# Two one-hot look-up products moved to the start of every expert step, and the TensorE loop rolled up, in a two-layer attention and mixture-of-experts trunk on one Trainium2 core

## The chip, the core and the metric

The kernel runs on one of the eight cores of a Trainium2 chip. A core has TensorE (matrix products, "PE" in the profile, with its weight loads in a row of their own, "PEld"), VectorE ("DVE"), ScalarE ("ACT"), GpSimd ("POOL") and SyncE ("SP", here the issuer of nearly all DMAs). The metric is the device time of one execution in microseconds, median of the runs. The engines run their own instruction streams and wait for each other by semaphores, which this kernel sets by hand.

## The reference

Two layers over 256 tokens of 1024 values. Each layer is a mixer (three token mixers and gates, one projection of 1024 to 6656 columns) and a mixture of experts; the change touches the experts alone:

```
scores = sigmoid(x @ router_w)                       # 256 tokens x 64 experts
idx, w = best 8 experts of each token, w scaled to sum 2.5
for each expert e:
    xe = the tokens routed to e
    h  = xe @ w_gate_up[e]                           # 1024 -> 512
    h  = silu(h[:, :256]) * h[:, 256:]
    y[tokens of e] += (h @ w_down[e]) * weight       # 256 -> 1024
y += shared expert;  x = LayerNorm(alpha * x + y)
```

All arithmetic is float32. The weights of the 64 experts are 6.3 MB for every two experts and are read once in each layer.

## The kernel before

An expert gets 56 of 64 slots. One **step** works on a pair of experts, and 32 steps make a layer. Two steps (an even and an odd one) share one **group** of four experts, number `m` in the code; the step is number `n`.

A step on TensorE is `pair_step` (L1463). In order: the *up* products (L1476, 16 of them, for each of 8 slices of the contraction one per expert, the two experts side by side in the two column halves of the array, 56 columns each); a quarter of the *gather* of the next group (L1432, it picks the tokens of four experts with a one-hot matrix, 8 products); half of the *combine* of the step before (L1457, 4 products that add expert results to the tokens); two transposes (L1488); another quarter of the gather; the second half of the combine; and the *down* products (L1500, 8 of them, again the two experts side by side, 64 columns each). Everything but up and down uses all 128 columns of the array. The last quarter of a gather, in odd steps, is followed by four small **picks** (L1440): the one-hot matrix as weights, times `picks`, 6 columns that hold the gate weights and token numbers of this group. Their result in `bank_t` gives for each slot its gate and its token, for both steps of the group.

VectorE takes that result at the end of the odd step (`picked`, L1151): three small reads of `bank_t` into `gate_s` and `token_s` (two columns each), then the one-hot matrix of the group after (`slots`, L984, which writes the single `onehot`) and `picks` (`gates`, L991). Within a step (`pair_step`, L1166) VectorE multiplies the activated half by gate and up half (L1171), copies the transposed result (L1174), makes `onehot_t` for the combine (L1178) and the low parts of the result (`y_lo`, L1182). ScalarE applies the activation (L728), copies the gathered tokens (L718) and the high parts `y_hi` (L738). SyncE reloads one of three weight slots as soon as its up and its down products are done.

The order of the work on every engine is the order in which the code is written. VectorE, ScalarE and SyncE run steps 2 to 25 in a hardware loop (`Fori`, on VectorE and ScalarE two rounds of twelve steps), and steps 26 to 29 in a second one. TensorE has steps 2 to 25 written out (L1520, a Python loop) and a hardware loop for steps 26 to 29 alone (L1526).

Of the kernel before, what the change touches and what calls it, by code (L numbers as in the profile page):

```python
# [23 lines left out]
F32R = mybir.dt.float32r  # L24
BF16 = mybir.dt.bfloat16
I32 = mybir.dt.int32
ALU = mybir.AluOpType
ACT = mybir.ActivationFunctionType
AX = mybir.AxisListType.X

P = 128
# [3 lines left out]
TT = S // P  # L35
# [6 lines left out]
FE = 256  # L42
KF = FE // P
SLOTS = 64
USED = 56
# [94 lines left out]
def build(nc, x, w_in, rel_bias, pool_w, pool_scale, lambda_q1, lambda_k1, lambda_q2, lambda_k2, subln_g,  # L140
# [3 lines left out]
    with ExitStack() as ctx:  # L144
        def sb(name, shape, dt=F32):
            return ctx.enter_context(nc.sbuf_tensor(name, shape, dt))
# [15 lines left out]
        ones_b = sb("ones_b", [P, P], BF16)  # L162
        gate_s = sb("gate_s", [P, 2])
        eps = sb("eps", [P, 2])
# [21 lines left out]
        picks = sb("picks", [P, TT, 2, 6], F32R)  # L186
        token_s = sb("token_s", [P, 2])
        onehot = sb("onehot", [P, TT, 2 * P], F32R)
        xe_odd = sb("xe_odd", [P, KD, 4 * USED])
        onehot_t = sb("onehot_t", [P, S], F32R)  # L190
# [87 lines left out]
        def const(name):  # L278
            a, b = CONST[name]
            return cst[:, a:b]  # L280
# [485 lines left out]
        def _(dve):  # L766
# [216 lines left out]

            def slots(col):  # L984

                iota = const("iota").unsqueeze(1).unsqueeze(1).to_broadcast([P, TT, 4, SLOTS])
                rank = slot_of[:, :, bass.ds(col, 4)].unsqueeze(3).to_broadcast([P, TT, 4, SLOTS])
                v.tensor_tensor(onehot[:].rearrange("p t (e c) -> p t e c", e=4), rank, iota,  # L988
                                ALU.is_equal).then_inc(s_ready, 1)
# [8 lines left out]
            for l in range(L):  # L998
                for task in PLAN:
# [144 lines left out]
                    if task == ("rank", 0, 0):  # L1144
                        ranks(l)
                        slots(0)
                        gating(l)
                        gates(0)
                        later_rounds(l)

                def picked(m, group, behind=True):  # L1151

                    dve.wait_ge(slots_turned, m + 1)
                    if behind:

                        dve.wait_ge(onehot_t_ready, 2 * m)
                    got = bank_t[:, 0:12].rearrange("p (u n) -> p u n", u=2)
                    for e in range(2):
                        rows = slice(SLOTS * e, SLOTS * e + SLOTS)
                        v.tensor_reduce(gate_s[rows, :], got[rows, :, 2 * e:2 * e + 2], AX, ALU.add).then_inc(gate_s_ready, 1)  # L1160
                    v.tensor_copy(token_s[:], got[:, :, 4]).then_inc(gate_s_ready, 1)

                    slots(4 * (group + 1))
                    gates(4 * ((group + 1) & (HALVES - 1)))

                def pair_step(n, m, odd, combined_before, following=None):  # L1166

                    bank_up, bank_other = (bank_even, bank_odd)[::-1 if odd else 1]
                    dve.wait_ge(gate_s_ready, 3 * m + 3)
                    dve.wait_ge(silu_ready, n + 1)  # L1170
                    v.scalar_tensor_tensor(out=hid[:], in0=hid[:], scalar=gate_s[:, odd:odd + 1], in1=bank_up[:, FE:2 * FE],  # L1171
                                           op0=ALU.mult, op1=ALU.mult).then_inc(hid_ready, 1)
                    dve.wait_ge(hid_turned, n + 1)
                    v.tensor_copy(hid_t[:], bank_up[:, 0:FE].rearrange("p (k n) -> p k n", k=KF)).then_inc(hid_t_ready, 1)  # L1174
                    if combined_before is not None:

                        dve.wait_ge(combined, combined_before)
                    v.tensor_scalar(onehot_t[:], const("tokens"), token_s[:, odd:odd + 1], None, ALU.is_equal).then_inc(onehot_t_ready, 1)  # L1178
                    for h in range(2):
                        dve.wait_ge(y_hi_ready, 2 * n + h + 1)  # L1180
                        part = slice(512 * h, 512 * h + 512)
                        v.tensor_tensor(y_lo[:, part], (bank_other, bank_up)[h][:], y_hi[:, part].bitcast(F32),  # L1182
                                        ALU.subtract).then_inc(y_ready, 1)
                    if following is not None:
                        picked(m + 1, following)

                picked(start, 0, behind=l > 0)
                for n in range(2):
                    pair_step(2 * start + n, start, n, 2 * start - l + 1 if n else None, 1 if n else None)
                with dve.Fori(0, LONG) as i:  # L1190
                    for u in range(TWELVE):
                        n = 2 * start + TWELVE * i + 2 + u
                        following = TWELVE // 2 * i + 2 + u // 2
                        pair_step(n, start + following - 1, u % 2, n - l, following if u % 2 else None)
                more = more_rounds(dve, l)
                with dve.Fori(0, short_loops(more)) as i:
                    for u in range(4):
                        n = 2 * start + 4 * i + SHORT_FROM + u
                        following = 2 * i + SHORT_FROM // 2 + 1 + u // 2
                        pair_step(n, start + following - 1, u % 2, n - l, following if u % 2 else None)  # L1200
                start = start + more * HALVES + HALVES
                for u in range(2):
                    n = 2 * start - 2 + u
                    pair_step(n, start - 1, u, n - l)
                    if u == 0 and l + 1 < L:
                        for c in range(WBUFS):
                            split_low(l + 1, c)
# [10 lines left out]
        def _(pe):  # L1218
# [54 lines left out]
            for l in range(L):  # L1273
# [145 lines left out]

                def gather(m, q):  # L1420

                    if q == 0:
                        pe.wait_ge(s_ready, m + 1 + l)
                    if q:

                        pe.wait_ge(xe_ready, 4 * m + q)
                    for c in range(2):
                        k = 2 * q + c
                        for t in range(TT):
                            for part in (xg_hi, xg_lo):  # L1430
                                picked = onehot[:, t, :].rearrange("p (e s) -> p e s", e=4)[:, :, 0:USED]
                                ins = mm(bank_gather[:, 4 * USED * c:4 * USED * c + 4 * USED], part[:, t, k, :], picked,  # L1432
                                         start=(t == 0 and part is xg_hi), stop=(t == TT - 1 and part is xg_lo))
                    ins.then_inc(gathered, 1)
                    if q == 3:

                        pe.wait_ge(gates_ready, 2 * (m + l) + 2)
                        for u in range(2):
                            for t in range(TT):
                                ins = mm(bank_t[:, 6 * u:6 * u + 6], onehot[:, t, P * u:P * u + P], picks[:, t, u, :],  # L1440
                                         start=(t == 0), stop=(t == TT - 1))
                        ins.then_inc(slots_turned, 1)

# [19 lines left out]
                def pair_step(n, m, half, first, odd, slot, loads, last=False):  # L1463

                    bank_up, bank_other = (bank_even, bank_odd)[::-1 if odd else 1]
                    pe.wait_ge(gu_in[slot], (32 if slot == 2 else 16) * loads)
                    if not first:
# [11 lines left out]
                    if not last:  # L1479
                        gather(m + 1, 2 * odd)  # L1480
                    if not first:

                        pe.wait_ge(y_ready, 2 * n)
                        pe.wait_ge(onehot_t_ready, n)
                        combine(0)
# [4 lines left out]
                    if not last:  # L1490
                        gather(m + 1, 2 * odd + 1)
                    if not first:
# [17 lines left out]
                for q in range(4):  # L1510
                    gather(start, q)
                    if q == 0:
                        pe.wait_ge(sh_ready, l + 1)
                    ins = down_shared(q // 2, q % 2)
# [3 lines left out]
                for n in range(2):  # L1518
                    pair_step(2 * start + n, start, 0, n == 0, n, n, loads_before(l, shorts, n) + 1)
                for i in range(LONG):  # L1520
                    for u in range(TWELVE):
                        slot = (2 + u) % 3
                        pair_step(2 * start + TWELVE * i + 2 + u, start + TWELVE // 2 * i + 1 + u // 2, (1 + u // 2) % 2, False,
                                  u % 2, slot, loads_before(l, shorts, slot) + TWELVE // 3 * i + (2 + u) // 3 + 1)
# [83 lines left out]
```

## Time and profile before

| | |
|---|---|
| median of 3 runs | 1536.01 us (1533.79 to 1540.48) |
| the profiled execution | 1533.79 us, of which the span is 1532.0 us |
| PE busy | 1489.3 us, 97% of the span |
| DVE, ACT, POOL busy | 36%, 27%, 2% |
| granted TensorE clock, mean | 0.994 of full |
| read from HBM | 494.05 MB |

The expert steps of the two layers lie from about 290 to 758 us and from about 1048 to 1516 us of the span. The chain of waits is the profile's account of what ended last, followed back; each of its rows is a start, a length and a kind of instruction. A matmul of float32 operands that is not in the rounded form stands as two records, so the 16 up products are 32 records and the 8 down products 16.

### The profile page before, as it was taken

How to read it: one execution, taken by the hardware profiler on the slowest of the kernel's cores; microseconds unless marked ns; L12 is line 12 of the kernel's file. 1: busy time of each engine (PE TensorE's matmuls, PEld its weight loads, DVE VectorE, ACT ScalarE, POOL GpSimd, SP SyncE). 2: the span in 40 equal slices, each digit the busy share in tenths (PEclk: the TensorE clock that was granted, in tenths of full speed). 3: DMA queues.
4: the chain of work that ended last, by engine and by line, in shares of the span. 5: the costliest groups of instructions: out<-in, count | busy, mean ns of one | idle time of the engine just before them, and what ended most of it. 6: DMA issues, size and time to landing. Idle time of an engine off the chain costs nothing.

```text
span 1532.0 us, 21722 instructions
## 1 busy us (share of the span) xinstructions
PE 1489.3 (97%) x8898; PEld 932.3 (61%) x8898; DVE 555.3 (36%) x990; ACT 407.3 (27%) x655; POOL 34.6 (2%) x30
## 2 busy tenths in 40 slices
PE   7999999999999999999899999999999999999996
PEld 7899995544444444444398999875444444444442
DVE  4567743422212222221545678352222222222124
ACT  4546521111111111111236445221111111111111
POOL 0111000000000000000001110000000000000000
PEclk9999999999999999999999999999999999999998
DMA  8544449699999999999634444587999999997992
GB/s 305 181 141 162 164 171 419 248 428 431 430 428 430 428 430 429 405 411 425 235 111 149 155 156 162 206 355 303 432 428 429 431 428 431 428 430 294 420 424 89
DMA packets 79768, 496.42 MB, mean 324 GB/s; under 512 B 6080, under 2 KB 11456, under 8 KB 46656
## 3 DMA queue, kind: packets, MB, share of 16 engines
q1 hardware_dynamic: 77392, 491.44, 78.4%
q10 hardware_dynamic: 2288, 3.67, 0.7%
q8 instruction: 71, 1.16, 0.3%
q14 instruction: 17, 0.14, 0.0%
HBM read 494.05 MB, written 1.05 MB: 323 GB/s over the span
## 4 chain that ended last, share of the span: by engine, by line
PE 95%; DVE 2%; ACT 2%; issue 0%; DMA 0%; SPq 0%; DVEq 0%
PE bank L1476 28%; PE bank L1318 18%; PE bank L1500 15%; PE bank L1432 8%; PE bank L1457 8%; PE bank L1388 5%; PE bank L1286 4%; PE bank L1247 2%; PE bank L1268 2%; PE bank L1488 1%; ACT w_hi L609 1%; PE bank L1448 1%; PE bank L1330 1%; PE bank L1440 1%; PE bank L1356 0%; PE bank L1236 0%
## 5 line engine op out<-in xcount | busy, mean ns | idle before, releaser
L1318 PE MATMUL bank<-x_hi,w_hi 128*128 128x256 f32 x704 | 201.9, 287 | 1.9 <-ACT arena L668 1.9
L1318 PE MATMUL bank<-x_hi,w_lo 128*128 128x256 f32 x704 | 199.2, 283 | 0.0
L1318 PE MATMUL bank<-x_lo,w_hi 128*128 128x256 f32 x704 | 199.2, 283 | 0.0
L804 DVE TENSOR_TENSOR w_lo<-ring_w,w_hi 128x2048 fp32r<-128x2048 f32 x63 | 144.0, 2288 | 70.1 <-ACT w_hi L609 70.0
L1182 DVE TENSOR_TENSOR y_lo<-bank,y_hi 128x512 fp32r<-128x512 f32 x128 | 88.5, 692 | 204.6 <-ACT y_hi L738 204.6
L1171 DVE SCALAR_TENSOR_TENSOR hid<-hid,gate_s,bank 128x256 f32<-128x256 f32 x64 | 30.8, 481 | 344.4 <-ACT hid L728 344.4
L1318 PEld LDWEIGHTS bank<-x_hi,w_hi 128*128 128x128 f32 x704 | 135.0, 192 | 5.8 <-ACT arena L668 2.7
L1432 PE MATMUL bank<-onehot,xg_hi 128*128 128x224 f32 x512 | 133.8, 300 | 4.3 <-DVE onehot L988 4.0
L738 ACT CAST y_hi<-bank 128x512 fp32r<-128x512 f32 x128 | 74.9, 585 | 233.4 <-PE bank L1500 233.4
L1318 PEld LDWEIGHTS bank<-x_lo,w_hi 128*128 128x128 f32 x704 | 135.0, 192 | 0.1
L1318 PEld LDWEIGHTS bank<-x_hi,w_lo 128*128 128x128 f32 x704 | 135.0, 192 | 0.0
L728 ACT ACTIVATE hid<-bank 128x256 f32<-128x256 f32 x64 | 24.5, 383 | 404.9 <-PE bank L1476 404.9
L1432 PEld LDWEIGHTS bank<-onehot,xg_hi 128*128 128x128 f32 x512 | 98.3, 192 | 55.4 <-issue 52.7
L609 ACT CAST w_hi<-ring_w 128x2048 fp32r<-128x2048 f32 x64 | 121.5, 1900 | 39.5 <-PE bank L1388 28.8
L1432 PE MATMUL bank<-onehot,xg_lo 128*128 128x224 f32 x512 | 120.9, 274 | 0.0
L1457 PE MATMUL bank<-y_hi,onehot_t 128*128 128x512 f32 x256 | 104.9, 410 | 2.8 <-DVE y_lo L1182 2.8
L1457 PE MATMUL bank<-y_lo,onehot_t 128*128 128x512 f32 x256 | 101.0, 395 | 0.0
L1432 PEld LDWEIGHTS bank<-onehot,xg_lo 128*128 128x128 f32 x512 | 98.1, 192 | 1.4 <-issue 1.4
L1500 PE MATMUL bank<-arena,hid_t 128*64 128x512 f32 x384 | 87.7, 598 | 0.0
L1500 PE MATMUL bank<-dn_a,hid_t 128*64 128x512 f32 x384 | 87.7, 598 | 0.0
L1476 PE MATMUL bank<-gu_a,arena 128*56 128x512 f32 x384 | 84.5, 593 | 0.0
L1476 PE MATMUL bank<-gu_a,xe_odd 128*56 128x512 f32 x384 | 84.4, 592 | 0.0
(197 smaller groups left out, 2001.4 us busy)
## 6 DMA issues: line engine op xcount, KB each, us to landing
gu_a<-in_expert_w_gate_up SPq DMA_DIRECT2D x24, 4096.0 KB, 16.4
arena<-in_expert_w_gate_up SPq DMA_DIRECT2D x24, 4096.0 KB, 16.8
ring_w<-in_expert_w_gate_up SPq DMA_DIRECT2D x32, 2048.0 KB, 12.3
ring_w<-in_w_in SPq DMA_DIRECT2D x25, 2048.0 KB, 8.3
dn_a<-in_expert_w_down SPq DMA_DIRECT2D x24, 2048.0 KB, 13.8
arena<-in_expert_w_down SPq DMA_DIRECT2D x24, 2048.0 KB, 13.7
dn_c<-in_expert_w_down SPq DMA_DIRECT2D x16, 2048.0 KB, 13.9
ring_w<-in_w_out SPq DMA_DIRECT2D x4, 2048.0 KB, 8.0
```

The lines of the kernel that those rows point to most:

```text
L609: nc.scalar.copy(chunk_part(w_hi, n), chunk_in(n)).then_inc(w_hi_ready, 1)
L738: nc.scalar.copy(y_hi[:, 512 * h:512 * h + 512], (bank_other, bank_up)[h][:]).then_inc(y_hi_ready, 1)
L804: v.tensor_tensor(chunk_part(w_lo, n), chunk_in(n), chunk_part(w_hi, n).bitcast(F32), ALU.subtract).then_inc(w_lo_ready, 1)
L1171: v.scalar_tensor_tensor(out=hid[:], in0=hid[:], scalar=gate_s[:, odd:odd + 1], in1=bank_up[:, FE:2 * FE], op0=ALU.mult, op1=ALU.mult).the ...
L1182: v.tensor_tensor(y_lo[:, part], (bank_other, bank_up)[h][:], y_hi[:, part].bitcast(F32), ALU.subtract).then_inc(y_ready, 1)
L1286: ins = mm(acc[t][h][:], merged[:, k, P * t:P * t + P], slot_of_block(n, KD)[:, k, :], start=(k == 0), stop=(k == KD - 1))
L1318: ins = mm(b[:, S * c:S * c + S], lhs, rhs, start=(k == 0 and a + w == 0), stop=(k == KD - 1 and a == 1))
L1388: ins = mm(b[:, S * c:S * c + S], w_parts[a][:, k, cols], (y_hi_of, y_lo_of)[w][i][:, k, :], start=(k == 0 and a + w == 0), stop=(k == KW ...
L1432: ins = mm(bank_gather[:, 4 * USED * c:4 * USED * c + 4 * USED], part[:, t, k, :], picked, start=(t == 0 and part is xg_hi), stop=(t == TT ...
L1457: ins = mm(acc[t][half][:], onehot_t[:, P * t:P * t + P], part[:, 512 * half:512 * half + 512], start=False, stop=True, skip_group_check=True)
L1476: ins = mm(bank_up[SLOTS * e:SLOTS * e + USED, :], xe_t[half][:, k, c:c + USED], gu[slot][:, e, k, :], start=(k == 0), stop=(k == KD - 1))
L1500: ins = mm((bank_other, bank_up)[h][SLOTS * e:SLOTS * e + SLOTS, :], hid_t[:, k, SLOTS * e:SLOTS * e + SLOTS], dn[slot][:, e, k, 512 * h:5 ...
```

## The change

The four picks after the last gather quarter go away. Instead each step begins with two picks for its own pair of experts (`cols`, half of the one-hot matrix), ahead of its up products. The result in `bank_t` is 6 columns and serves one step. VectorE reads it in each step: three small reads per step into one-column `gate_s` and `token_s`, where it had three per two steps; the making of the one-hot matrix two groups ahead and of the next `picks` moves from the end of an odd step to just behind these reads in the odd step. `onehot` gets a second half, so that the new matrix does not overwrite the one that picks and gather still use. Steps 2 to 25 on TensorE become a hardware loop of two rounds of twelve steps.

```diff
-        onehot = sb("onehot", [P, TT, 2 * P], F32R)
+        onehot = sb("onehot", [P, 2, TT, 2 * P], F32R)
...
                         later_rounds(l)
+                        slots(4, 1)
...
-                def picked(m, group, behind=True):
-
-                    dve.wait_ge(slots_turned, m + 1)
-                    if behind:
-
-                        dve.wait_ge(onehot_t_ready, 2 * m)
-                    got = bank_t[:, 0:12].rearrange("p (u n) -> p u n", u=2)
+                def pair_step(n, odd, combined_before, following=None, half=0):
+
+                    bank_up, bank_other = (bank_even, bank_odd)[::-1 if odd else 1]
+                    dve.wait_ge(slots_turned, n + 1)
                     for e in range(2):
                         rows = slice(SLOTS * e, SLOTS * e + SLOTS)
-                        v.tensor_reduce(gate_s[rows, :], got[rows, :, 2 * e:2 * e + 2], AX, ALU.add).then_inc(gate_s_ready, 1)
-                    v.tensor_copy(token_s[:], got[:, :, 4]).then_inc(gate_s_ready, 1)
-
-                    slots(4 * (group + 1))
-                    gates(4 * ((group + 1) & (HALVES - 1)))
...
+                        v.tensor_reduce(gate_s[rows, :], bank_t[rows, 2 * e:2 * e + 2], AX, ALU.add).then_inc(gate_s_ready, 1)
+                    v.tensor_copy(token_s[:], bank_t[:, 4:5]).then_inc(gate_s_ready, 1)
+                    if following is not None:
+
+                        slots(4 * (following + 1), half)
+                        gates(4 * (following & (HALVES - 1)))
+                    dve.wait_ge(gate_s_ready, 3 * n + 3)
...
                     ins.then_inc(gathered, 1)
-                    if q == 3:
-
-                        pe.wait_ge(gates_ready, 2 * (m + l) + 2)
-                        for u in range(2):
-                            for t in range(TT):
-                                ins = mm(bank_t[:, 6 * u:6 * u + 6], onehot[:, t, P * u:P * u + P], picks[:, t, u, :],
-                                         start=(t == 0), stop=(t == TT - 1))
-                        ins.then_inc(slots_turned, 1)
...
+                    cols = slice(P * odd, P * odd + P)
+
+                    pe.wait_ge(gates_ready, 2 * m + 2)
+                    if not first:
+                        pe.wait_ge(onehot_t_ready, n)
+                    for t in range(TT):
+                        ins = mm(bank_t[:, 0:6], onehot[:, half, t, cols], picks[:, t, odd, :], start=(t == 0), stop=(t == TT - 1))
+                    ins.then_inc(slots_turned, 1)
+
                     pe.wait_ge(gu_in[slot], (32 if slot == 2 else 16) * loads)
...
                         pe.wait_ge(y_ready, 2 * n)
-                        pe.wait_ge(onehot_t_ready, n)
                         combine(0)
...
-                for i in range(LONG):
+                with pe.Fori(0, LONG) as i:
```

TensorE before, around the end of step 1 and the start of step 2 of layer 0; `dn`/`arena,hid_t` are the down products, `xe_odd` (the gathered tokens) the up products:

```order
L1432 MATMUL bank<-onehot,xg_lo 128x224
L1440 MATMUL bank<-picks,onehot 128x6 x4
L1457 MATMUL bank<-y_hi,onehot_t 128x512
L1457 MATMUL bank<-y_lo,onehot_t 128x512
L1457 MATMUL bank<-y_hi,onehot_t 128x512
L1457 MATMUL bank<-y_lo,onehot_t 128x512
L1500 MATMUL bank<-arena,hid_t 64x512 x8
L1476 MATMUL bank<-ring_w,xe_odd 56x512 x16
```

The same place after the change (ISA rows are waits on a register's value):

```order
L1439 MATMUL bank<-y_lo,onehot_t 128x512
L1490 MATMUL bank<-arena,hid_t 64x512 x8
L1510 UNCONDITIONAL_BRANCH
L1510 ISA
L1452 ISA
L1454 MATMUL bank<-picks,onehot 128x6 x2
L1457 ISA
L1460 ISA
L1464 ISA
L1467 MATMUL bank<-ring_w,xe_odd 56x512 x4
```

The picks stood between two full-width products; two of them now stand between the down products of one step and the up products of the next, which were neighbours.

VectorE before, at the end of layer 0: the last two rows of step 30, the splitting of the next layer's first weights (`w_lo`), and the start of step 31:

```order
L1180 REGISTER_ALU
L1182 TENSOR_TENSOR y_lo<-bank,y_hi 128x512
L804 TENSOR_TENSOR w_lo_54<-ring_w,w_hi_51 128x2048
L804 TENSOR_TENSOR w_lo_55<-ring_w,w_hi_52 128x2048
L804 TENSOR_TENSOR w_lo_56<-ring_w,w_hi_53 128x2048
L1171 SCALAR_TENSOR_TENSOR hid<-hid,gate_s,bank 128x256
```

And after the change:

```order
L1175 REGISTER_ALU
L1177 TENSOR_TENSOR y_lo<-bank,y_hi 128x512
L804 TENSOR_TENSOR w_lo_54<-ring_w,w_hi_51 128x2048
L804 TENSOR_TENSOR w_lo_55<-ring_w,w_hi_52 128x2048
L804 TENSOR_TENSOR w_lo_56<-ring_w,w_hi_53 128x2048
L1158 TENSOR_REDUCE gate_s<-bank 64x1 x2
L1159 COPY token_s<-bank 128x1
L1164 ISA
L1166 SCALAR_TENSOR_TENSOR hid<-hid,gate_s,bank 128x256
```

The three small reads of step 31 now stand between the splitting and the gated product.

## Rows read from the trace of the kernel before

**Rows 1.** The page: busy time, share of the span, instructions.
```profile
PE 1489.3 (97%) x8898; PEld 932.3 (61%) x8898; DVE 555.3 (36%) x990; ACT 407.3 (27%) x655; POOL 34.6 (2%) x30
```

**Rows 2.** Waits of SyncE's queue, whole span: us in total, times, longest.
```profile
SPq L502 <- PE bank L1500: 405.8, 58, 7.6
SPq L498 <- PE bank L1476: 370.1, 58, 21.2
```

**Rows 3.** Busy time by stretch: us; PE, PEld, DVE, ACT, POOL; clock, DMA share, GB/s.
```profile
320.00:600.00 280.00, 280.00 (x1446) 130.67 (x1444) 61.38 (x154) 49.77 (x95) 0.00 (x0) 1.00 1.01 429
1050.00:1400.00 350.00, 349.80 (x1808) 164.07 (x1806) 74.52 (x185) 62.30 (x119) 0.00 (x0) 1.00 1.00 426
```

**Rows 4.** Chain of waits, an odd step and the next: start us, us, what.
```profile
509.87 6.87 PE bank L1476 x32
516.74 1.09 PE bank L1432 x8
...
518.99 0.89 PE bank L1432 x8
519.88 0.35 PE bank L1440 x4
520.22 1.03 PE bank L1457 x4
521.25 3.58 PE bank L1500 x16
524.84 6.87 PE bank L1476 x32
...
532.78 0.95 PE bank L1457 x4
...
539.36 6.87 PE bank L1476 x32
```

**Rows 5.** Chain of waits, layer 0's first step; last row is step 31 of layer 1.
```profile
288.14 1.82 PE bank L1448 x4
289.96 7.01 PE bank L1476 x32
...
1509.23 1.13 PE bank L1457 x4
```

**Rows 6.** Timeline, from up products to gather: start us, us, engine, line, what.
```profile
383.64 0.60 PE L1476 MATMUL bank<-gu_a,xe_odd 128*56 128x512 f32 x2
384.17 0.19 PEld L1432 LDWEIGHTS bank<-onehot,xg_hi 128*128 128x128 f32 x1 [0.82 <-issue]
384.38 0.27 PE L1432 MATMUL bank<-onehot,xg_lo 128*128 128x224 f32 x1
```

**Rows 7.** Timeline, from down products to up, and VectorE beside them.
```profile
405.81 0.69 DVE L1182 TENSOR_TENSOR y_lo<-bank,y_hi 128x512 fp32r<-128x512 f32 x1 [2.14 <-ACT y_hi L738]
406.26 0.60 PE L1500 MATMUL bank<-arena,hid_t 128*64 128x512 f32 x2
406.57 0.26 PEld L1476 LDWEIGHTS bank<-ring_w,arena 128*56 128x56 f32 x4 [0.59 <-issue]
406.69 0.60 PE L1476 MATMUL bank<-ring_w,arena 128*56 128x512 f32 x2
```

**Rows 8.** The weight loads' waits, whole span: us in total, times, longest.
```profile
PEld bank L1476 <- DVE y_lo L1182: 19.0, 33, 0.6
```

**Rows 9.** Timeline of VectorE and ScalarE around their loop's jump after step 13.
```profile
496.61 0.34 DVE L1160 TENSOR_REDUCE gate_s<-bank 64x2 f32<-64x4 f32 x2
496.98 0.16 DVE L1161 COPY token_s<-bank 128x2 f32<-128x2 f32 x1
497.66 0.24 DVE L994 CAST picks<-gate_parts 128x8 fp32r x2
502.67 0.48 DVE L1171 SCALAR_TENSOR_TENSOR hid<-hid,gate_s,bank 128x256 f32<-128x256 f32 x1 [4.77 <-ACT hid L728]
502.25 0.38 ACT L728 ACTIVATE hid<-bank 128x256 f32<-128x256 f32 x1 [6.28 <-PE bank L1476]
```

**Rows 10.** Timeline of VectorE at layer 0's end, steps 30 to 31.
```profile
745.44 6.69 DVE L804 TENSOR_TENSOR w_lo<-ring_w,w_hi 128x2048 fp32r<-128x2048 f32 x3
752.04 0.47 DVE L1171 SCALAR_TENSOR_TENSOR hid<-hid,gate_s,bank 128x256 f32<-128x256 f32 x1
```

**Rows 11.** DMA queues from 480 to 500 us: packets, MB, share of 16 engines.
```profile
q8 instruction: 1, 0.02, 0.3%
```

**Rows 12.** The picks' line, whole span: duration ns min/median/max, first and last start.
```profile
L1440 PE MATMUL bank<-picks,onehot x128: 171/252/252, 287.6 to 1484.6; 128*128 128x6 f32 x128
```

More of the change, by code:

```diff
@@ L162, in build @@
         ones_b = sb("ones_b", [P, P], BF16)
-        gate_s = sb("gate_s", [P, 2])
+        gate_s = sb("gate_s", [P, 1])
         eps = sb("eps", [P, 2])
@@ L186, in build @@
         picks = sb("picks", [P, TT, 2, 6], F32R)
-        token_s = sb("token_s", [P, 2])
-        onehot = sb("onehot", [P, TT, 2 * P], F32R)
+        token_s = sb("token_s", [P, 1])
+        onehot = sb("onehot", [P, 2, TT, 2 * P], F32R)
         xe_odd = sb("xe_odd", [P, KD, 4 * USED])
@@ L982, in later_rounds, with slots @@
                 settle()
-            def slots(col):
+            def slots(col, half):
                 iota = const("iota").unsqueeze(1).unsqueeze(1).to_broadcast([P, TT, 4, SLOTS])
                 rank = slot_of[:, :, bass.ds(col, 4)].unsqueeze(3).to_broadcast([P, TT, 4, SLOTS])
-                v.tensor_tensor(onehot[:].rearrange("p t (e c) -> p t e c", e=4), rank, iota,
+                v.tensor_tensor(onehot[:, half].rearrange("p t (e c) -> p t e c", e=4), rank, iota,
                                 ALU.is_equal).then_inc(s_ready, 1)
@@ L1145, in _ @@
                         ranks(l)
-                        slots(0)
+                        slots(0, 0)
                         gating(l)
@@ L1149, in _ @@
                         later_rounds(l)
-                def picked(m, group, behind=True):
-                    dve.wait_ge(slots_turned, m + 1)
-                    if behind:
-                        dve.wait_ge(onehot_t_ready, 2 * m)
-                    got = bank_t[:, 0:12].rearrange("p (u n) -> p u n", u=2)
+                        slots(4, 1)
+                def pair_step(n, odd, combined_before, following=None, half=0):
+                    bank_up, bank_other = (bank_even, bank_odd)[::-1 if odd else 1]
+                    dve.wait_ge(slots_turned, n + 1)
                     for e in range(2):
                         rows = slice(SLOTS * e, SLOTS * e + SLOTS)
-                        v.tensor_reduce(gate_s[rows, :], got[rows, :, 2 * e:2 * e + 2], AX, ALU.add).then_inc(gate_s_ready, 1)
-                    v.tensor_copy(token_s[:], got[:, :, 4]).then_inc(gate_s_ready, 1)
-                    slots(4 * (group + 1))
-                    gates(4 * ((group + 1) & (HALVES - 1)))
-                def pair_step(n, m, odd, combined_before, following=None):
-                    bank_up, bank_other = (bank_even, bank_odd)[::-1 if odd else 1]
-                    dve.wait_ge(gate_s_ready, 3 * m + 3)
+                        v.tensor_reduce(gate_s[rows, :], bank_t[rows, 2 * e:2 * e + 2], AX, ALU.add).then_inc(gate_s_ready, 1)
[4 more added lines that the diff above has]
+                    dve.wait_ge(gate_s_ready, 3 * n + 3)
                     dve.wait_ge(silu_ready, n + 1)
-                    v.scalar_tensor_tensor(out=hid[:], in0=hid[:], scalar=gate_s[:, odd:odd + 1], in1=bank_up[:, FE:2 * FE],
+                    v.scalar_tensor_tensor(out=hid[:], in0=hid[:], scalar=gate_s[:, 0:1], in1=bank_up[:, FE:2 * FE],
                                            op0=ALU.mult, op1=ALU.mult).then_inc(hid_ready, 1)
@@ L1177, in pair_step @@
                         dve.wait_ge(combined, combined_before)
-                    v.tensor_scalar(onehot_t[:], const("tokens"), token_s[:, odd:odd + 1], None, ALU.is_equal).then_inc(onehot_t_ready, 1)
+                    v.tensor_scalar(onehot_t[:], const("tokens"), token_s[:, 0:1], None, ALU.is_equal).then_inc(onehot_t_ready, 1)
                     for h in range(2):
@@ L1183, in pair_step @@
                                         ALU.subtract).then_inc(y_ready, 1)
-                    if following is not None:
-                        picked(m + 1, following)
-                picked(start, 0, behind=l > 0)
                 for n in range(2):
-                    pair_step(2 * start + n, start, n, 2 * start - l + 1 if n else None, 1 if n else None)
+                    pair_step(2 * start + n, n, 2 * start - l + 1 if n else None, 1 if n else None, 0)
                 with dve.Fori(0, LONG) as i:
@@ L1192, in _ @@
                         n = 2 * start + TWELVE * i + 2 + u
-                        following = TWELVE // 2 * i + 2 + u // 2
-                        pair_step(n, start + following - 1, u % 2, n - l, following if u % 2 else None)
+                        pair_step(n, u % 2, n - l, TWELVE // 2 * i + 2 + u // 2 if u % 2 else None, (1 + u // 2) % 2)
                 more = more_rounds(dve, l)
@@ L1198, in _ @@
                         n = 2 * start + 4 * i + SHORT_FROM + u
-                        following = 2 * i + SHORT_FROM // 2 + 1 + u // 2
-                        pair_step(n, start + following - 1, u % 2, n - l, following if u % 2 else None)
+                        pair_step(n, u % 2, n - l, 2 * i + SHORT_FROM // 2 + 1 + u // 2 if u % 2 else None, (1 + u // 2) % 2)
                 start = start + more * HALVES + HALVES
@@ L1203, in _ @@
                     n = 2 * start - 2 + u
-                    pair_step(n, start - 1, u, n - l)
+                    pair_step(n, u, n - l)
                     if u == 0 and l + 1 < L:
@@ L1418, in _, with gather @@
                             shared_up(half, 1).then_inc(shared_up_done, 1)
-                def gather(m, q):
+                def gather(m, q, half):
                     if q == 0:
@@ L1430, in gather @@
                             for part in (xg_hi, xg_lo):
-                                picked = onehot[:, t, :].rearrange("p (e s) -> p e s", e=4)[:, :, 0:USED]
+                                picked = onehot[:, half, t, :].rearrange("p (e s) -> p e s", e=4)[:, :, 0:USED]
                                 ins = mm(bank_gather[:, 4 * USED * c:4 * USED * c + 4 * USED], part[:, t, k, :], picked,
@@ L1479, in pair_step @@
                     if not last:
-                        gather(m + 1, 2 * odd)
+                        gather(m + 1, 2 * odd, 1 - half)
                     if not first:
                         pe.wait_ge(y_ready, 2 * n)
-                        pe.wait_ge(onehot_t_ready, n)
                         combine(0)
@@ L1490, in pair_step @@
                     if not last:
-                        gather(m + 1, 2 * odd + 1)
+                        gather(m + 1, 2 * odd + 1, 1 - half)
                     if not first:
@@ L1510, in _ @@
                 for q in range(4):
-                    gather(start, q)
+                    gather(start, q, 0)
                     if q == 0:
```

## Prediction, before the changed kernel was run

> **What bounds the kernel now.** I read the page first: TensorE is busy 97% of the span, VectorE 36%, ScalarE 27% [rows 1]. A busy TensorE need not be a full one, so the next views were the waits and the granted clock. In the two expert stretches the clock is 1.00 and TensorE is busy for all of 280.00 us in the one and 349.80 of 350.00 in the other [rows 3]; in neither did the waits list a single idle TensorE with a releaser, neither a DMA nor another engine. The DMA engines are busy as well, share 1.00 to 1.01 at 426 to 429 GB/s [rows 3], so this is a stage with two resources near their limit. Which of them sets the pace is told by SyncE's queue: it waits for the down and the up products, 405.8 and 370.1 us in all [rows 2], so a load starts when TensorE lets a slot go, and TensorE is never seen waiting for the load. TensorE's own instruction order is therefore the bound.
>
> The chain shows what a step is made of. An odd step runs from 509.87 to 524.84, 14.97 us, the next from 524.84 to 539.36, 14.52 [rows 4]. The 0.45 between them is the four picks: 0.35 for themselves, and 1.03 instead of 0.95 for the combine behind them, whose weight load has nothing long to hide under. I take 0.35 + 0.09 = 0.44.
>
> **What is removed.** 16 groups in each of 2 layers, 32 x 0.44 = 14.1 us off the path. All of it is on the path, since there is nothing else there to wait for.
>
> **What is added on TensorE.** Two picks at the start of each of 64 steps, as many picks as before (128 [rows 12]). Their place is what differs. Before, down products (two experts side by side in column halves) ran straight into up products of the same kind. Now a full-width product stands between. The rows price each crossing:
>
> - From column halves to full width. The gather behind the up products takes 1.09, the one later in the step 0.89 [rows 4]: 0.20. The combine behind the up products takes 1.13 where it otherwise takes 0.95 [rows 4, 5]: 0.18. I take 0.19. The timeline shows what it is: the last pair of up records begins at 383.64 and, at 0.43 per pair, ends at 384.07; the full-width weight load begins only at 384.17, after 0.82 idle, and the second gather product at 384.38, 0.21 after the first [rows 6], where 0.89 / 8 = 0.11 is usual [rows 4]. So 0.10 nothing runs, and 0.10 of weight load lies bare.
> - From full width to column halves. Layer 0's first up products, behind the shared expert's, take 7.01 against 6.87 [rows 4, 5]: 0.14.
> - The two picks themselves: 0.35 / 4 = 0.09 each, 0.17.
>
> The Trainium skill, TensorEngine Tiling (Array Packing), section Tiling Modes, says that a change of tiling mode drains the array, where going on in another tile of the same mode does not. The 0.82 us in which the weight load stands still agrees with it. Were there no such rule, a pick would cost here what it costs there, and the sum for TensorE would be nought.
>
> So one block is 0.19 + 0.14 + 0.17 = 0.50. Not all may add: the second pick streams only 6 columns, so its own slot is little more than the start of the next drain, and that could take off up to 0.09. Bounds for the block: 0.33 (both crossings, the picks free) and 0.55 (picks at the full 0.44 / 4 each). Less than that, down to nothing, is the second of the rivals below. I take 0.48, nearest to the measured sum. It is paid at 61 steps: not at the first of a layer, which already has full-width products ahead of it, and not at step 31 of layer 0 (below). 61 x 0.48 = 29.3. The first steps pay two picks each, 0.2, together 0.4.
>
> The waits ahead of the picks cost nothing. `picks` and the one-hot half are made a step or more earlier, and `onehot_t` of the step before is made at the start of its down products, over 3 us before. Behind the picks queue the up products and, through them, everything; were one of the waits late, it would show in full.
>
> **What is added on VectorE.** Three more small reads in each even step, 0.37 + 0.16 by their starts, about 0.5 us [rows 9], and the one-hot and `picks` work now lies behind them. It is covered: from the end of `picks` to the next gated product VectorE stands idle 4.77 us [rows 9]. That cover is gone at one place, step 31 of layer 0. There three weight splittings run 6.69 us from 745.44 and the gated product begins at 752.04, right on their heels [rows 10]. The three reads now stand between: +0.5 once, and it is this that ends last there, not the picks. In return the one-hot matrix is ready a step earlier, which gains nothing: in the steady stretches TensorE never waited for it.
>
> **The loop on TensorE.** Steps 2 to 25 now jump back once in each layer. The waits become sums over a register; steps 26 to 29 and all of layer 1 are such already, and layer 1's stretch is as fully busy as layer 0's [rows 3], so they are free. The trace has no backward jump of TensorE. VectorE and ScalarE have one after step 13, hidden in idle times of 4.77 and 6.28 us [rows 9], so a jump costs between nought and 4.8 us; below nought it cannot go, as the written-out steps show no gap that it could close. I take 0.5, near the low end: TensorE has 3.58 us of down products queued when the jump comes, and an instruction block's transfer takes 0.3% of 16 x 20 us, about 1 us [rows 11]. Two jumps: +1.0, range 0 to 9.6. The Trainium skill, Runtime: NRT & Kernel Launch, section Instruction fetch mechanics, speaks against this edit: a taken branch to a block that is not at hand stalls until that is fetched. No row shows such a stall uncovered; by the rule and the one packet of the row it would be about 1 us per jump if nothing covered it, 2 in all instead of my 1.
>
> **The sum**, against the profiled execution of 1533.8 us: -14.1 + 29.3 + 0.4 + 0.5 + 1.0 = +17.1, so 1550.9. That execution was 2.2 us under the median of the runs; against the median of 1536.0 it is 1553.1. I forecast 1553. With the low block and free jumps it is -14.1 + 20.1 + 0.9 = +6.9 (1542.9), with the high block and dear jumps -14.1 + 33.6 + 0.9 + 9.6 = +30 (1566). Its own range is 1546 to 1559.
>
> **The rivals.**
>
> *The DMAs set the pace (no change).* The share of 1.00 to 1.01 speaks for it. Then whatever is put on TensorE is absorbed as long as a step stays within the transfer time, and the result is 1536. Against it: 6.29 MB per step at 429 GB/s is 14.66 us, 0.09 less than the mean step of 14.75, and no up product is seen waiting for its load. It would also need the block to be nearly free. Chance 0.12, including smaller mixtures that end within 0.5%.
>
> *The picks fall into a wait that is there (faster).* At 33 steps the weight load of the up products is released by y_lo, 19.0 us in all, 0.58 each [rows 8]. If TensorE's pipe really stood still there for 0.3 us or more (matmul ends are modelled), picks placed ahead of that wait ran in dead time; the added block would shrink to nothing and the 14.1 removed would be net: 1522. It decides from the point at which y_lo ends more than 0.22 us (half of 0.44) behind the last down products. Against it: y_lo ends at 406.50, the last down pair, begun at 406.26 and 0.43 long, at 406.69, and the up products start at exactly that moment [rows 7]. Chance 0.05.
>
> *The jump is dear (slower still).* If the block of instructions jumped to has to be fetched through queues full of weights, 2 x 4.8 us instead of 1: 1562. For it, the full DMA share; against it, the cover of 3.6 us. Chance 0.10.
>
> The forecast has the remaining 0.73.
>
> **How the numbers follow.** 0.5%, about what a measurement of this kernel can tell from no change, is 7.7 us: 1528.3 to 1543.7. Slower: 0.73 + 0.10, less a little for the low block, 0.82. Within: 0.13. Faster: 0.05. The range leaves out the faster rival and most of the no-change one on the low side and the dear ends on the high side: 1541 to 1562.
>
> **What would show it.** In the chain of the changed kernel, between 3.58 for down and the up products, a piece of picks x2 of about 0.3 and up products of about 7.0 instead of 6.87; steps of 15.0 us, odd and even alike; the combine behind the last gather quarter back at 0.93 to 0.95 in odd steps. A weight load of the picks that begins about 0.1 us after the last down pair ends, with some 0.8 idle before it. A DMA share just below 1 in the expert stretches. At the ends of step 13 a gap on TensorE of under 1 us. I am wrong if steps stay at 14.75 us (DMAs), if the picks start before the down products end (no drain), or if TensorE waits at the picks for VectorE's `picks` or `onehot_t`.

## The result, and the profile after

The changed kernel takes 1560.43 us in the median of 4 runs (1559.47 to 1561.96) against 1536.09 us before, a ratio of 1.0165 with a 95% interval of 1.0146 to 1.0183. It is slower by 24.3 us, where the forecast was 1553, 17 us slower. The profiled execution took 1556.72 us, 22.9 more than that of before. The page of the changed kernel, in the form of [rows 1] and with the queue that brings the engines' instructions:

```profile
PE 1506.3 (97%) x8898; PEld 933.4 (60%) x8898; DVE 567.6 (37%) x1082; ACT 407.6 (26%) x655; POOL 34.5 (2%) x30
...
q8 instruction: 77, 1.26, 0.3%
```

TensorE has as many products as before and is busy 17 us longer. The instruction queue moved 77 blocks of 16 KB; before it was 71. The DMA share in the expert stretches is 1.00 and 0.99, where it was 1.01 and 1.00 [rows 3], a little lower, as forecast.

The chain of waits of the changed kernel shows a step, where [rows 4] showed two:

```profile
314.41 3.58 PE bank L1490 x16
317.99 0.32 PE bank L1454 x2
318.30 7.01 PE bank L1467 x32
...
327.56 0.89 PE bank L1422 x8
328.45 0.94 PE bank L1439 x4
329.39 3.58 PE bank L1490 x16
332.97 0.32 PE bank L1454 x2
```

From down to down it is 14.98 us, odd or even, where it was 14.97 and 14.52. The picks (L1454) take 0.32 between down and up, and the up products behind them 7.01 instead of 6.87. The combine behind the gather is down from 1.03 to 0.94.

The timeline at that place, to be held against [rows 7]:

```profile
316.96 1.03 PE L1490 MATMUL bank<-arena,hid_t 128*64 128x512 f32 x4
317.92 0.30 PEld L1454 LDWEIGHTS bank<-picks,onehot 128*128 128x128 f32 x2 [0.81 <-issue]
```

The picks' weight load is preceded by 0.81 us of idle weight loading. The first row holds the last two pairs of down products; at 0.43 per pair, as the prediction counts them, they end at 317.82, and the load begins 0.10 later, as the gather's did in [rows 6]. Without a change of tiling the next load came early: in [rows 7] it begins at 406.57, 0.12 before the down products end.

The other cost stands at one place in each layer, the end of step 13, where TensorE's new loop jumps back. In layer 0, then in layer 1:

```profile
494.17 3.58 PE bank L1490 x16
497.75 2.46 issue
500.21 0.38 PE bank L1454 x2
500.59 4.43 PE bank L1467 x19
505.03 0.30 issue
505.32 3.21 PE bank L1467 x13
...
512.60 3.58 PE bank L1490 x16
```

```profile
1262.95 3.58 PE bank L1490 x16
1266.53 3.41 issue
1269.94 0.38 PE bank L1454 x2
1270.33 8.73 PE bank L1467 x32
...
1283.12 3.58 PE bank L1490 x16
```

"issue" is time in which the engine waited for nothing that the profile shows: no semaphore, no DMA of data. Layer 0 loses 18.43 - 14.98 = 3.45 us, in a first gap of 2.46 and in a second pause inside the up products. Layer 1 loses 1283.12 - 1262.95 - 14.98 = 5.19: a gap of 3.41, and up products of 8.73 without a gap in them. The granted clock tells the two layers apart. The busy times by stretch (us; PE, PEld, DVE, ACT, POOL; clock, DMA share, GB/s):

```profile
500.00:503.00 3.00, 2.79 (x14) 1.19 (x16) 0.47 (x3) 0.00 (x0) 0.00 (x0) 1.00 0.98 418
...
1270.00:1273.00 3.00, 3.00 (x12) 1.09 (x14) 0.47 (x3) 0.00 (x0) 0.00 (x0) 0.68 0.95 404
1273.00:1276.00 3.00, 3.00 (x14) 0.98 (x12) 0.00 (x0) 0.00 (x0) 0.00 (x0) 0.75 0.98 412
```

After the gap of 2.46 the clock stayed at full; the 0.93 us that these up products lost are the pause of 0.30 and smaller delays. After the gap of 3.41 part of the next 6 us ran at the lower level, 1.2 instead of 2.4 GHz. By the clock's rows that takes away 3 x 0.32 + 3 x 0.25 = 1.71 us, and the up products took 8.73 - 7.01 = 1.72 longer.

The sum in the profiled execution: 61 blocks x 0.46 = 28.1, the jumps 3.45 + 5.19 = 8.6, the first steps' picks and VectorE's reads at layer 0's end about 0.8, less 14.1: +23.4, against 22.9 by the spans. All the executions of this kernel have mean clocks of 0.987 to 0.992, and the profiled one, with 0.992, is the fastest. So the fall of the clock probably comes more often than once in most of them; that is argued from the list of executions and not shown in a trace.

### The profile page after: what moved, and what is told of

Its sections match the earlier page's. It is cut to its first block, busy times and chain, and to the rows that moved or that the text cites. A ratio compares the mean times of both kernels' runs of the same rounds, so it can differ in the third digit from the quotient of the medians.

```text
span 1554.9 us, 21996 instructions
## 1 busy us (share of the span) xinstructions
PE 1506.3 (97%) x8898; PEld 933.4 (60%) x8898; DVE 567.6 (37%) x1082; ACT 407.6 (26%) x655; POOL 34.5 (2%) x30
## 4 chain that ended last, share of the span: by engine, by line
PE 95%; DVE 2%; ACT 2%; issue 1%; DMA 0%; SPq 0%; DVEq 0%
PE bank L1467 29%; PE bank L1308 18%; PE bank L1490 15%; PE bank L1422 8%; PE bank L1439 8%; PE bank L1378 4%; PE bank L1276 4%; PE bank L1237 2%; PE bank L1258 2%; PE bank L1454 1%; PE bank L1478 1%; ACT w_hi L609 1%; PE bank L1430 1%; PE bank L1320 1%; PE bank L1346 0%
## 5 line engine op out<-in xcount | busy, mean ns | idle before, releaser
L1467 PE MATMUL bank<-arena 128*56 128x512 f32 x384 | 85.0, 595 | 0.0
```

Source lines behind the costliest of these rows:

```text
L1467: ins = mm(bank_up[SLOTS * e:SLOTS * e + USED, :], xe_t[half][:, k, c:c + USED], gu[slot][:, e, k, :], start=(k == 0), stop=(k == KD - 1))
```

## The experiments

Two theories were to be told apart from others: that a block of picks between down and up products costs two changes of tiling, and that the backward jump on TensorE costs a fetch.

**The loop taken out again.**

```diff
-                with pe.Fori(0, LONG) as i:
+                for i in range(LONG):
```

> The changed kernel with TensorE's steps 2 to 25 written out again, nothing else. Theory (two costs: the picks' block between down and up products, and the loop's jump on TensorE): only the block's cost stays, 61 x 0.46 + 0.3 + 0.5 - 14.1 = +14.9 over the kernel before, so 1551, and no idle TensorE at step 14. Rival (the jump stall is a stall of the new waits, which would stand without a loop too): 1560, with the idle time before the picks of step 14 still there.

Measured: 1551.32 us, ratio 1.0104 (1.0086 to 1.0122). The chain of this kernel at step 14:

```profile
498.42 0.32 PE bank L1454 x2
498.74 7.01 PE bank L1467 x32
```

There is no gap, and the block is unchanged. The change without its loop is worth +15.5 us against 1535.85 of the kernel before, measured beside it.

**The loop alone, on the kernel before.** The same two lines exchanged the other way.

> The kernel before with only the loop on TensorE for steps 2 to 25. Theory: each backward jump stops TensorE for 2.5 to 3.4 us plus some under 1 us in the up products, and where the gap makes the clock fall another 1.7 us: 7 to 10 us in all, 1543 to 1546. Rival (the stall in the changed kernel came from the picks that stood right behind the jump): within 2 us of 1536.

Measured: 1545.35 us, ratio 1.0054 (1.0038 to 1.0071), +9.5. The two parts add up: 15.5 + 9.5 = 25.0 of 24.3 measured together. The chain at the jump in layer 0, without any picks behind it:

```profile
491.97 3.61 PE bank L1500 x16
...
496.22 0.70 DVE y_lo L1182
496.92 1.32 issue
498.24 4.49 PE bank L1476 x18
502.74 0.54 issue
503.27 3.59 PE bank L1476 x14
```

The down products end at 495.58 and up begins at 498.24, 2.66 us later. The chain leads through y_lo because that came last by the profile, but y_lo is done at 496.92 and 1.32 us follow in which nothing is waited for. In layer 1 the gap is 3.28 us long and the clock falls behind it; its up products take 8.78. The steps with the jump are 4.45 and 5.21 us longer than other even ones, 9.7 in all. The stall belongs to the jump and not to the picks behind it.

**The picks among full-width products.** The two picks of a step are made in the step before, behind its second gather quarter; VectorE works as in the changed kernel, with one wait more, for its own `onehot_t`. No loop.

```diff
                         gather(m + 1, 2 * odd + 1, 1 - half)
+                    if not (last and odd):
+                        pick(m + odd, half ^ odd, 1 - odd)
```

> The changed kernel without the loop, and with each step's two picks made already in the step before, behind its second gather quarter, among full-width products. VectorE reads bank_t per step as in the changed kernel, with one more wait on its own onehot_t. Theory (the crossings between column halves and full width are the cost, not the number of picks or VectorE's reads): steps of 14.52 + 0.22 = 14.75, total 1536 to 1538. Rival (picks per step or VectorE's extra reads cost by themselves): stays near 1551.

Measured: 1536.56 us, ratio 1.0008 (0.9996 to 1.0021), no difference from before. A step in its chain:

```profile
518.89 0.89 PE bank L1424 x8
519.77 0.13 PE bank L1452 x2
519.90 1.04 PE bank L1441 x4
520.95 3.58 PE bank L1494 x16
524.53 6.87 PE bank L1468 x32
```

The picks cost 0.13 and the combine behind them 1.04 instead of 0.94: 0.23 per step, half of the 0.44 that four cost together. Up products are back at 6.87. So making picks in every step, VectorE's 92 further instructions and the doubled one-hot matrix lengthen none of these steps, and the place of the picks is the cost. Only the last step of layer 0 is longer, which the next section takes up.

**The picks in column halves.** Same place as in the changed kernel, but four products of 64 columns, so that down, picks and up are all in one tiling. They are in plain float32 instead of the rounded form, two records each. No loop.

```diff
-                        ins = mm(bank_t[:, 0:6], onehot[:, half, t, cols], picks[:, t, odd, :], ...)
+                        for e in range(2):
+                            rows = slice(SLOTS * e, SLOTS * e + SLOTS)
+                            ins = mm(bank_t[rows, 0:6], onehot[:, half, t, cols][:, rows].bitcast(F32), ...)
```

> The changed kernel without the loop, with the picks at the start of a step done in the two column halves of the array (four products of 64 columns, in plain float32, so two records each, instead of two rounded ones of 128 columns), so that down, picks and up stay in one tiling. Theory (a change of tiling drains the array and bares a weight load, 0.10 + 0.10 on one side and 0.14 on the other): the block falls from 0.46 to between 0.10 and 0.45 (eight short weight loads, in pairs, 0.05 to 0.11 each), the up products are back at 6.87, and the total is 1529 to 1549. Rival (any short product at this place costs this much, whatever its tiling): 1551 or more, since there are more of them.

Measured: 1536.63 us, ratio 1.0012 (0.9997 to 1.0027). The chain:

```profile
524.98 0.18 PE bank L1456 x8
525.16 6.91 PE bank L1470 x32
```

Eight records take less here (0.18 + 0.04) than two took in full width (0.32 + 0.14). The rival that any short product at this place costs as much has fallen. What differs is the tiling, and with it the width of the picks' weight loads; the next experiment separates the two. The Trainium skill, TensorEngine Tiling (Array Packing), section Tiling Modes, states that a change of mode drains the array; the trace agrees, with 0.46 against 0.22 for the same result in the same place.

**The picks made twice.** In full width, as in the changed kernel. No loop.

```diff
+                    for again in range(2):
+                        for t in range(TT): ...
```

> The changed kernel without the loop, with the two picks at the start of each step made twice (four products). Theory (the block is mostly the two crossings, each pick a bare weight load of 0.09 to 0.11): the block between down and up grows from 0.32 to 0.50 to 0.54, and up stays at 7.01. Rival (each pick behind a drain pays its whole latency): the block doubles to 0.6 or more.

Measured once: 1563.4 us. The chain:

```profile
517.20 0.54 PE bank L1455 x4
517.73 7.01 PE bank L1468 x32
```

Two more picks cost 0.22, 0.11 each, and the up products do not change. So of the block's 0.46, 0.22 are the two picks and 0.24 the two crossings, of which 0.14 stand in the up products. That a pick's 0.11 is its weight load, which nothing hides, is argued and not shown: eight records of half the width took 0.18 there, so it is not a fixed price per record.

**The jump behind the up products.** The body of the loop begins behind the up products of a step, so that 32 records are queued at the jump and not 16.

```diff
+                head(*of(0, 1))
                 with pe.Fori(0, LONG) as i:
                     for u in range(TWELVE):
-                        ...pair_step(...)
+                        tail(*of(i, 1 + u))
+                        head(*of(i, 2 + u))
+                tail(*of(LONG, 1))
```

> The changed kernel with its loop on TensorE turned by part of a step: the body begins behind the up products, so the jump comes while 32 up records (7 us) are queued, where it came behind 16 down records (3.6 us). Work and order on TensorE are the same. Theory (the jump costs its fetch less the queued work: 3.58 + 2.46 or 3.41 is about 6 to 7 us of fetch): the queued 7 us hide it, total 1551 to 1552 like the kernel without a loop, no idle TensorE over 0.5 us after the jump and no drop of the clock. Rival (TensorE's queue is not deep enough to hold the 64 instructions of an up block, or the jump first waits for all that is queued): the idle time stays, 1558 to 1562.

Measured: 1555.70 us, ratio 1.0119 (1.0104 to 1.0135). It lies between the ratios of the kernel without a loop, 1.0104, and of the changed one, 1.0165; the interval of the first overlaps its own, so the traces have to tell what the jump still costs. The chain in layer 1 at the jump, and a stretch at the one in layer 0:

```profile
1261.89 1.85 issue
1263.74 1.15 PE bank L1422 x8
```

```profile
493.00:495.00 2.00, 0.19 (x3) 0.10 (x1) 0.48 (x1) 0.38 (x1) 0.00 (x0) 1.00 0.99 414
495.00:498.00 3.00, 3.00 (x15) 2.52 (x16) 0.00 (x0) 0.53 (x1) 0.00 (x0) 0.66 1.09 462
```

The gap is 1.81 and 1.85 us, where it was 2.46 and 3.41. The whole step loses 1.9 in layer 1, and 3.5 in layer 0, where the clock fell behind the jump. My expectation failed: 3.4 us of further queued work shortened the gaps by 0.65 and 1.56 us. The rival failed too, since they did shorten. The packets of the instruction queue say more. The last one to start before TensorE goes on starts here at 492.38 in layer 0 and 1261.13 in layer 1, 0.7 to 0.8 us before the up products end. In the changed kernel it starts at 497.53 and 1266.59, and in the kernel with the loop alone at 495.46 and 1261.17, from 0.2 before the down products' end to 0.3 behind it. TensorE goes on 2.5 to 3.4 us after that start, in all six. That this packet brings the block jumped to is inferred from its place. If it does, then of the work queued in front of the jump at most 0.8 us lies over the packet and what follows it, where I had reckoned with all of it. A queue that holds less than a whole up block would fit, and so would a sequencer that reaches the jump late, or a request that lies waiting before its packet starts; which of them it is stays open.

**A short jump, many times.** At four steps in each layer, two more picks and a hardware loop of eight rounds over two picks, ahead of the step's own two. The big loop is left out.

```diff
+                        with pe.Fori(0, 8) as _r:
+                            for t in range(TT):
+                                mm(bank_t[:, 0:6], onehot[:, half, t, cols], picks[:, t, odd, :], ...)
```

> The changed kernel without the big loop, but at four steps (written-out steps 2, 8, 14 and 20 of each layer) the picks are followed by a hardware loop of eight rounds over the same two picks, so that TensorE jumps back seven times over a few instructions. Theory (the stall is the fetch of instructions that are no longer at hand): a short jump costs well under 0.5 us a round, picks included, and no gap of 2 us appears. Rival (any backward jump drains TensorE and refetches): 2 to 6 us a round, over 15 us per place.

Measured once: 1571.01 us. The chain at step 8 of layer 0:

```profile
414.42 0.32 PE bank L1455 x2
414.73 1.79 PE bank L1458 x16
416.52 0.22 PE bank L1460 x2
416.74 7.01 PE bank L1473 x32
```

Sixteen picks in 1.79 us are 0.11 each, the same as the written-out ones where the picks are made twice. Seven jumps back over a few instructions cost nothing. So it is not jumping that costs but jumping far: the body of the big loop is twelve steps long, and its first instructions come from memory again. The instruction queue shows it, with 77 blocks in both kernels with the jump behind the down products where the same kernels without it move 71, and 75 in the one with the turned loop. How short a body must be to cost nothing was not tried between these two. The Trainium skill, Runtime: NRT & Kernel Launch, section Instruction fetch mechanics, says that a taken branch stalls on a fetch if its target is outside the window at hand; the trace agrees for both kinds. At steps 2 and 14 of layer 0 this kernel showed something else, told below.

**A version meant to beat both.** No loop on TensorE, picks at the start of the step in column halves, with a bf16 one-hot matrix and three bf16 parts of each gate, so that a pick is one record.

```diff
-        picks = sb("picks", [P, TT, 2, 6], F32R)
+        picks = sb("picks", [P, TT, 2, 7], BF16)
+        onehot_b = sb("onehot_b", [P, TT, 2 * P], BF16)
...
+                            ins = mm(bank_t[rows, 0:7], onehot_b[:, t, cols][:, rows], picks[:, t, odd, :], ...)
```

> A version meant to beat both: no loop on TensorE, picks at the start of a step in column halves, from a second one-hot matrix in bf16 and gates split in three bf16 parts (token numbers up to 256 are exact), so each pick is one record instead of two. VectorE writes one more one-hot matrix every second step. Theory: the block falls from 0.18 to about 0.10 and total is 1530 to 1533, 0.2 to 0.4% under the kernel before. Rival (the fixed cost per product, not the weight load, makes the block): no gain, 1536; or VectorE's extra work shows and it is slower.

Measured: 1529.67 us, ratio 0.9957 (0.9944 to 0.9971), faster than the kernel before by 0.4% and 31 us under the changed one. The chain:

```profile
525.45 0.04 PE bank L1472 x3
525.49 6.91 PE bank L1486 x32
```

The block costs 0.04 + 0.04. The step is 14.60 us, less than the 14.66 that I had worked out as its transfer time, and only one of them waits for a load:

```profile
PE bank L1486 <- DVE y_lo L1192: 1.4, 1, 1.4
```

This is step 31 of layer 0. The profile puts the wait down to `y_lo`, but the `y_lo` that the up products need had ended at 742.61. Their weights landed at 744.30, 21.8 us after their load was issued, and they begin at 744.42. The loads of the last five steps landed 14.8 us apart, so at 14.60 TensorE takes them faster than they come, and the lead that they had is used up by the end of the layer. In the kernel before, the load of that step had landed 5.8 us ahead of its products. The DMAs are thus the next bound, and this version touches it. It costs 0.8 us: the last step of layer 0 takes 14.63 from down to down, where that with float32 halves takes 13.99 and 0.14 less was due. With it the numbers close, since the two ratios, 1.0012 and 0.9957, are 8.4 us apart, where 64 x 0.14 = 9.0 was to be saved.

## Why the prediction was right, and where a step of it missed

The direction, slower, was right, and the range of 1541 to 1562 holds the 1560.43. The forecast's own range, 1546 to 1559, does not. That the wide range holds it is in part luck: the sum without the jumps was right within 1 us, but the jumps cost some nine times what I had put for them, and the result lies 1.6 us inside the end of the range.

- *What bounds the kernel.* Right. Every change of TensorE's order came out in the time at its full length, and in the kernel before, the loads landed 5 us and more ahead of their up products late in the layer. The rival of no change has fallen. Its margin was as small as I had reckoned it: at 14.60 us per step, in the bf16 version, the loads no longer keep up.
- *What is removed.* Right: 0.44 per group; the combine went from 1.03 to 0.94.
- *The block.* 0.48 taken, 0.46 measured (0.32 + 7.01 - 6.87). That the two agree so well is two errors against each other. The crossings by themselves are smaller than the 0.33 that I took for them, 0.24: back to column halves it is 0.14 as forecast, but to full width 0.10 instead of 0.19. The picks are dearer, 0.22 instead of 0.17. The 0.19 had 0.10 of bare weight load in it, which the picks' own price contains already; that this is why the sum came out high is argued. The kernel without a loop, 1551.3, agrees with the part of the sum without jumps: 1536.0 - 14.1 + 29.3 + 0.9 = 1552.1.
- *The picks in a wait that is there (faster).* Fallen: the up products begin 0.3 later.
- *VectorE.* Right. Its reads are covered in the ordinary steps. The step at layer 0's end, from down to down, went from 13.42 (740.58 to 754.00) to 13.99 (750.71 to 764.70), 0.57 where 0.5 was forecast, and it is 13.99 as well with the picks among full-width products, where no block is added. In its chain the splitting ends at 762.12, the three reads fill 762.18 to 762.71, and the gated product begins at 762.74.
- *The waits on a register's value.* Right: steps inside the loop are 14.98 like those outside.
- *The jump.* This is the step that missed. I took 0.5 us for each, "near the low end", and the two cost 8.6 us in the profile and 9.5 in the timed runs. The range for it, nought to 9.6, came from VectorE's and ScalarE's jumps, which were hidden. They bounded the cost of their own jumps and not that of TensorE's: its jump in layer 1 cost 5.2 us, more than the 4.8 that I had as the most. I let the 3.58 us of queued down products stand against one block's transfer of 1 us. Both were wrong. The packet takes about 0.9 us, but TensorE stands for 2.5 to 3.4 us behind the queued products, and the packet that fits starts only about when these end; a second pause can follow, and the clock can fall, for another 1.7 us. The rival that had this, the dear jump with 2 x 4.8 = 9.6 us and 1562, was nearer to the result than the forecast, and I had given it 0.10. Its reason, a fetch that has to go through queues full of weights, was not tested: in every run the jump came with a DMA share near 1.

## What to carry to other kernels

Where TensorE runs products in column halves, a full-width product in between costs two changes of tiling beside itself; put small products where their tiling already runs, or give them that tiling. A hardware loop with a long body on the engine that sets the pace is not free: look for the first far jump of that engine in a trace. If there is none, another engine's hidden jump is no bound for it, and work queued ahead of the jump is no cover for the whole: here 3.6 us of it left 2.5 to 3.4 us bare, and 7.0 us left 1.8. An idle time of TensorE should be priced with the clock that may follow it, 1.7 us here. And a step shorter than its transfers can run for a while on loads that are already there, before one wait shows.

## What the runs showed that was not expected

The clock fell after idle times of 3.41 us in the changed kernel and 3.28 in the one with the loop alone, and not after their others of 2.46 and 2.66; in the kernel with the turned loop it fell after a gap of 1.81 in layer 0 and not after one of 1.85 in layer 1. The length of the gap alone does not decide it in these runs.

It also fell without any idle time. In the kernel with short jumps, behind 20 picks of 6 columns from 320.81 to 323.14, TensorE was busy throughout:

```profile
321.00:323.00 2.00, 2.00 (x20) 2.00 (x19) 0.69 (x1) 0.45 (x1) 0.00 (x0) 1.00 1.01 434
323.00:326.00 3.00, 3.00 (x12) 0.97 (x13) 0.47 (x3) 0.00 (x0) 0.00 (x0) 0.71 0.99 423
```

The up products behind the picks took 8.71 instead of 7.01. It happened at two of the eight such places, steps 2 and 14 of layer 0; at the six others the same picks left the clock at full.
